# Two decoder layers on eight cores: full-array gating bias and state space output, gating weights loaded first, six PSUM banks for the mixers, a shaken order

## What was changed

The gating bias was a matmul of 8 rows against 8 rows; it becomes one over all 128 rows, the other 120 being zeros. The state space output wrote two halves of 64 output partitions, each from 64 columns of weights; now each matmul has 128 columns of weights, of which 64 are zeros (the tiles are laid out as x, 0, x), and the four of a pair accumulate. The matrix of ones becomes a column of ones read with a step of zero. In blocks 1 to 3 the gating weights are issued ahead of the values'. Trunk tiles take banks 5 to 0 only, and the first block's scores lose the pair 0-1. The urgency of each segment gets a random term within plus or minus 3 us, from a fixed seed.

```diff
+SEED, SHAKE = 48, 3.0
...
-        urge[x] = (r[0], n) if isinstance(r, tuple) else (0, -way[x] + r)
+        urge[x] = (r[0], n) if isinstance(r, tuple) else (0, -way[x] + r + jolt[x])
...
-M1 = [7, 6, 5, 4, 3, 2, 1, 0]
+M1 = [5, 4, 3, 2, 1, 0]
...
-            self.sbk = [4, 2, 0] if first else [4, 2]
+            self.sbk = [4, 2] if first else [4, 2]
...
             else:
+                load_a(b, B)
+                yield
                 load_v(b, B)
-                load_a(b, B)
                 yield
...
-    gbs = R3[96:104, :]
+    gz = sb("gz", [128, 128], BF16)
+    gbs = gz[96:104, :]
...
-                e.run(e.matmul(ps[:, k, 0:256], gbs, cB[96:104, CB_HEAD:CB_HEAD + 4].unsqueeze(2).to_broadcast([8, 4, 64]), start=True, stop=False))
+                e.run(e.matmul(ps[:, k, 0:256], gz[:], cB[:, CB_HEAD:CB_HEAD + 4].unsqueeze(2).to_broadcast([128, 4, 64]), start=True, stop=False))
...
+                if s:
+                    e.wait_ge(*e.at('v', b, 7))          # act_c, ahead of mixC
...
+    pair = lambda ap, g, r: ap.rearrange("p g x d -> p g (x d)")[:, g, r * 64:r * 64 + 128]
...
                 for hh in range(4):
-                    o = ps[(hh % 2) * 64:(hh % 2 + 1) * 64, k, (hh // 2) * 128:(hh // 2 + 1) * 128]
-                    e.run(e.matmul(o, xdt[:, hh * 64:(hh + 1) * 64], MT[:, hh * 128:(hh + 1) * 128], start=True, stop=False))
-                    i = e.run(e.matmul(o, Sbf[:, hh * 64:(hh + 1) * 64], Cdec[:, hh * 128:(hh + 1) * 128], start=False, stop=True))
+                    g, r = hh // 2, hh % 2
+                    o = ps[:, k, g * 128:(g + 1) * 128]
+                    e.run(e.matmul(o, pair(xdt, g, r), MT[:, hh * 128:(hh + 1) * 128], start=(r == 0), stop=False))
+                    i = e.run(e.matmul(o, pair(Sbf[:], g, r), Cdec[:, hh * 128:(hh + 1) * 128], start=False, stop=(r == 1)))
...
+            for k, tiles in enumerate(B.sets):
+                set_free(e, B, b, k)
+                e.run(e.memset(tiles[4][:, :, 1, :], 0.0)).then_inc(*e.mark('xz', b, k))
```

More of the change, by code:

```diff
@@ L248, in segments, with urgency @@
     return out
-def urgency(parts, ranks, urge):
+def urgency(parts, ranks, urge, shake):
     maker, nexts, left, way = {}, {}, {}, {}
@@ L266, in urgency @@
                     left[p] = left.get(p, 0) + 1
+    jolt = {(e, k, n): shake() for e in ENGS for k, segs in enumerate(parts[e]) for n in range(len(segs))}
     todo = [x for x in left if left[x] == 0]
@@ L281, in urgency, with rehearse @@
                 todo.append(p)
-def rehearse(streams):
+def rehearse(streams, seed=None):
     plan = Plan()
@@ L291, in rehearse @@
         parts[e] = [segments(e, fn) for rank, fn in streams[e]]
-    urgency(parts, ranks, urge)
+    seed = SEED if seed is None else seed
+    dice = np.random.RandomState(seed)
+    urgency(parts, ranks, urge, lambda: dice.uniform(-SHAKE, SHAKE) if seed else 0.0)
     heads = {e: [None] * len(parts[e]) for e in ENGS}
@@ L522 @@
 FB = [0, 1, 2, 3, 4, 5, 6, 7]
-M1 = [7, 6, 5, 4, 3, 2, 1, 0]
+M1 = [5, 4, 3, 2, 1, 0]
+FIRST_M1 = [5, 4, 3, 2, 1, 0]
 def att_tiles(S, hd):
@@ L596, in build @@
     cB = sb("cB", [128, NCB], BF16)
-    onesb = sb("onesb", [128, 128], BF16)
+    ones2 = sb("ones", [128, 2], BF16)
     colp = sb("colp", [128, NCOLP], F32)
@@ L601, in build @@
     wsTm = sb("wsTm", [128, 4, 128], BF16)
-    dtp = sb("dtp", [128, 6, 32], F32)
+    dtp = sb("dtp", [128, 5, 32], F32)
     atm3 = tp[:, 1024:1024 + 384].bitcast(F32)
     R3 = sb("R3", [128, 128], BF16)
-    gbs = R3[96:104, :]
+    gz = sb("gz", [128, 128], BF16)
+    gbs = gz[96:104, :]
     hist = sb("hist", [128, 2, 16], F32)
@@ L610, in build @@
     Sst = sb("Sst", [128, 256], F32)
-    Sbf = sb("Sbf", [128, 256], BF16)
+    Sbf = sb("Sbf", [128, 2, 3, 64], BF16)
     ps = es.enter_context(nc.psum_tensor("ps", [128, 8, 512], F32))
@@ L617, in build @@
     bd32b = cB[:, CB_BD32:CB_BD32 + 128]
+    onesb = ones2[:, 0:1].to_broadcast([128, 128])
     Uf = cF[:, CF_U:CF_U + 128]
@@ L621, in build @@
     lo64, hi64 = slice(0, 64), slice(64, 128)
+    ends = lambda ap: ap[:, :, 0:3:2, :]
+    gr = lambda ap, n: ap.rearrange("p (g r) -> p g r", g=2).unsqueeze(3).to_broadcast([128, 2, 2, n])
+    quad = lambda ap: ap.rearrange("p (g r d) -> p g r d", g=2, r=2)
+    pair = lambda ap, g, r: ap.rearrange("p g x d -> p g (x d)")[:, g, r * 64:r * 64 + 128]
     h4 = lambda ap: ap.rearrange("p (h d) -> p h d", h=4)
@@ L625, in build @@
     Ab = small[:, 8:12]
-    dtr, dtm, dt8, atm, acs, dte = [dtp[:, k, :] for k in range(6)]
+    dtr, dtm, dt8, atm, acs = [dtp[:, k, :] for k in range(5)]
+    dte = dtm
     def view(buf, off, shape, dt):
@@ L638, in __init__ @@
             self.m2 = [0, 1, 2, 3, 4, 5] if first else [5, 4, 3, 2]
-            self.sbk = [4, 2, 0] if first else [4, 2]
+            self.sbk = [4, 2] if first else [4, 2]
+            self.m1 = FIRST_M1 if first else M1
             self.wV = view(mt, 10 * KB, [8, 260], BF16)
@@ L665, in __init__ @@
                 self.sets.append((q.alloc([512], F32), q.alloc([512], F32), q.alloc([512], BF16), q.alloc([512], BF16),
-                                  q.alloc([256], BF16), q.alloc([256], BF16), q.alloc([256], BF16)))
+                                  q.alloc([2, 3, 64], BF16), q.alloc([256], BF16), q.alloc([256], BF16)))
             q = Bump(xr, r0 + 8 * KB, r0 + 12 * KB) if first else Bump(wx, 0, 8 * KB)
@@ L921, in dve_param @@
     def dve_param(e):
-        e.run(e.memset(onesb[:], 1.0)).then_inc(*e.mark('ones', 0))
+        e.run(e.memset(ones2[:], 1.0)).then_inc(*e.mark('ones', 0))
         e.run(e.memset(neghalf, -0.5)).then_inc(*e.mark('const', 0))
         e.run(e.memset(vb[:, :, :, 64:65], 1.0)).then_inc(*e.mark('const', 1))
+        e.run(e.memset(gz[:], 0.0)).then_inc(*e.mark('const', 2))
         yield
@@ L959, in dve_param @@
             e.wait_ge(*e.at('gf', li, 3))
+            e.wait_ge(*e.at('const', 2))
             e.run(e.scalar_tensor_tensor(gbs, gf, cF[96:104, CF_M4 + 1:CF_M4 + 2], gh, ALU.mult, ALU.add)).then_inc(*e.mark('gf', li, 4))
@@ L1038, in pe_n1 @@
             for s in range(2):
-                o = ps[:, e.take(('n1', b, s), M1, freed=[('n1l', b, s)]), :]
+                o = ps[:, e.take(('n1', b, s), B.m1, freed=[('n1l', b, s)]), :]
                 for w in e.given('n1', b, s):
@@ L1043, in pe_n1 @@
                     e.wait_ge(*e.at('n1p' if n1_on_pool(b, c) else 'n1a', b, s, c))
-                    e.run(e.matmul(o, onesb[:], B.nsq[c % 2], start=c == 0, stop=c == 7)).then_inc(*e.mark('n1m', b, s, c))
+                    e.run(e.matmul(o, onesb, B.nsq[c % 2], start=c == 0, stop=c == 7)).then_inc(*e.mark('n1m', b, s, c))
                     yield
@@ L1074, in pe_v @@
                 s, tl = tok(t)
-                k = e.take(('v', b, t), M1, freed=[('va' if t % 2 else 'dtr', b, t)])
+                k = e.take(('v', b, t), B.m1, freed=[('va' if t % 2 else 'dtr', b, t)])
                 for w in e.given('v', b, t):
@@ L1083, in pe_v @@
             e.wait_ge(*e.at('cf', 0))
-            k = e.take(('dt', b), M1, freed=[('dte', b)])
+            k = e.take(('dt', b), B.m1, freed=[('dte', b)])
             for w in e.given('dt', b):
@@ L1158, in pe_a @@
                 s, tl = tok(t)
-                k = e.take(('pa', b, t), M1, freed=[('ag', b, t)])
+                k = e.take(('pa', b, t), B.m1, freed=[('ag', b, t)])
                 for w in e.given('pa', b, t):
@@ L1173, in pe_g @@
                 vnb, yab = B.abuf[t % B.na][2:4]
-                k = e.take(('pg', b, t), M1, freed=[('mixA', b, t)])
+                k = e.take(('pg', b, t), B.m1, freed=[('mixA', b, t)])
                 for w in e.given('pg', b, t):
@@ L1273, in pe_c @@
             for s, cc in C_ORDER:
-                k = e.take(('pc', b, s, cc), M1, freed=[('pcx', b, s, cc)])
+                k = e.take(('pc', b, s, cc), B.m1, freed=[('pcx', b, s, cc)])
                 for w in e.given('pc', b, s, cc):
@@ L1281, in pe_c @@
                 yield
-                k = e.take(('cw', b, s, cc), M1, freed=[('mixC', b, s, cc)])
+                k = e.take(('cw', b, s, cc), B.m1, freed=[('mixC', b, s, cc)])
                 for w in e.given('cw', b, s, cc):
@@ L1382, in z @@
             def z(s, zc):
-                k = e.take(('z', b, s, zc), M1, freed=[('zs', b, s, zc)])
+                k = e.take(('z', b, s, zc), B.m1, freed=[('zs', b, s, zc)])
                 for w in e.given('z', b, s, zc):
@@ L1394, in proj @@
                 wp, col = (B.wB1, 256 + cb * 128) if cb < 2 else (B.wB2, (cb - 2) * 128)
-                k = e.take(('bp', b, s, cb), M1, freed=[('ci', b, s, cb)])
+                k = e.take(('bp', b, s, cb), B.m1, freed=[('ci', b, s, cb)])
                 for w in e.given('bp', b, s, cb):
@@ L1406, in conv @@
                 ci = B.cin[cb % 2]
-                k = e.take(('cv', b, s, cb), M1, freed=[('cu', b, s, cb)])
+                k = e.take(('cv', b, s, cb), B.m1, freed=[('cu', b, s, cb)])
```

(27 more changed lines are left out.)

## The program it belongs to

```python
for i in range(2):
    h = rms_norm(x, norm1_w[i])
    pa, pb, pc, pd = split(h @ w_in[i])       # 512, 1028, 256, 768 columns
    ya = gmlp_mixer(pa, ...)                  # A: gelu, norm of v, u * (tril(ws) @ v + bs) in chunks
    yb = ssd_mixer(pb, ...)                   # B: conv, then y = (C B * decay) @ (x dt) + C @ state
    yc = pool_mixer(pc, ...)                  # C: trailing means of 2, 4, 8, 16
    yd = diff_attn_mixer(pd, ...)             # D: differential attention with ALiBi
    x = x + concat(ya, yb, yc, yd) @ w_out[i]
    h = rms_norm(x, norm2_w[i])
    x = x + (silu(h @ wg[i]) * (h @ wu[i])) @ wd[i]
```

## Baseline

| what | value |
|---|---|
| median of 3 runs | 1792.19 us (1787.82 to 1792.22) |
| profiled execution | 1793.57 us, span of its slowest core 1792.0 us |
| spans of the eight cores | 1768.4 to 1792.0 us |
| TensorE busy | 1644.8 us, 92% of the span |
| VectorE / ScalarE / GpSimd busy | 60% / 45% / 35% |
| chain that ended last | TensorE 80%, VectorE 7%, DMA 5%, GpSimd 4%, ScalarE 3% |
| granted TensorE clock, mean | 0.961 |
| TensorE busy and granted clock, 90 to 180 us | 63.8 of 90 us, 0.81 |
| the same, 180 to 270 us | 70.9 of 90 us, 0.71 |
| the same, 1260 to 1350 us | 89.5 of 90 us, 1.00 |

### Profiler output for the unedited kernel

How to read it: one execution, slowest core, us unless ns; L and a number is a source line. 1 busy time by engine, 2 the same in 40 slices (tenths; PEclk the granted TensorE clock), 3 DMA queues, 4 the chain that set the end, 5 groups by cost and what they waited for, 6 DMA issues and landing times.

```text
span 1792.0 us, 25229 instructions; the slowest of 8 cores (1768.4 to 1792.0 us)
## 1 busy us (share of the span) xinstructions
PE 1644.8 (92%) x9954; PEld 765.9 (43%) x10140; DVE 1070.3 (60%) x1975; ACT 814.9 (45%) x1226; POOL 621.6 (35%) x835
## 2 busy tenths in 40 slices
PE   3886687999999999989999999799999999999998
PEld 1442333444444444443444444444444444444443
DVE  2797437876653345677856547577676333755555
ACT  1656733344368772323355663323445887211110
POOL 2467843543323322125333543034442333100000
PEclk8997598999999999999999999899999999999999
DMA  8501966142473106980423707941425600964433
GB/s 150 79 1 21 204 114 88 22 71 28 67 130 71 13 1 154 169 122 1 71 37 58 141 1 127 214 71 24 71 36 83 119 2 6 230 106 71 71 48 106
DMA packets 123477, 143.29 MB, mean 80 GB/s; under 512 B 9168, under 2 KB 91616, under 8 KB 123360
## 3 DMA queue, kind: packets, MB, share of 16 engines
q0 software_dynamic: 100912, 99.07, 37.9%
q1 hardware_dynamic: 22448, 42.60, 7.3%
HBM read 223.95 MB, written 16.78 MB: 134 GB/s over the span
## 4 chain that ended last, share of the span: by engine, by line
PE 80%; DVE 7%; DMA 5%; POOL 4%; ACT 3%; issue 2%; DVEq 0%; SPq 0%; ACTq 0%; POOLq 0%
PE ps L2045 31%; PE ps L2025 16%; PE ps L1061 13%; PE ps L1945 6%; PE ps L1846 4%; PE ps L1801 4%; DMA s_mix<-w_in 4%; PE ps L1414 2%; DVE s_hT L1968 1%; DVE s_hT L1053 1%; DMA s_x<-w_in 1%; PE ps L2008 1%; DVE s_x L2096 1%; POOL s_small L1241 0%; PE ps L1570 0%
## 5 line engine op out<-in xcount | busy, mean ns | idle before, releaser
L2045 PE MATMUL ps<-s_hT,s_ring 128*128 128x512 bf16 x2724 | 652.2, 381 | 14.4 <-DVE s_x L2096 3.6
L2045 PEld LDWEIGHTS ps<-s_hT,s_ring 128*128 128x128 bf16 x2816 | 262.8, 98 | 311.3 <-issue 17.2
L2025 PE MATMUL ps<-s_act,s_ring 128*128 128x512 bf16 x1367 | 328.4, 379 | 5.4 <-DVE s_act L2086 2.5
L2096 DVE TENSOR_TENSOR s_x<-s_x,ps 128x512 f32<-128x512 f32 x384 | 253.9, 684 | 80.7 <-PE ps L2025 78.3
L2071 ACT ACTIVATE s_sg<-ps 128x512 f32<-128x512 f32 x176 | 104.9, 597 | 354.6 <-PE ps L2045 350.9
L2080 DVE SCALAR_TENSOR_TENSOR s_sg<-s_sg,ps 128x512 f32<-128x512 f32 x176 | 120.7, 686 | 210.4 <-ACT s_sg L2071 209.8
L2025 PEld LDWEIGHTS ps<-s_act,s_ring 128*128 128x128 bf16 x1408 | 130.3, 98 | 150.9 <-DVE s_act L2086 4.5
L1061 PE MATMUL ps<-s_hT,s_x 128*128 128x512 bf16 x752 | 179.6, 386 | 11.2 <-DMA s_x<-w_in 10.4
L2086 DVE SCALAR_TENSOR_TENSOR s_act<-s_sg,ps 128x512 bf16<-128x512 f32 x176 | 120.7, 686 | 71.3 <-PE ps L2045 70.0
L1061 PEld LDWEIGHTS ps<-s_hT,s_x 128*128 128x128 bf16 x768 | 75.0, 99 | 101.4 <-issue 14.2
L1801 PE MATMUL ps<-s_x,s_k 32*128 32x512 bf16 (+3 forms) x668 | 103.9, 348 | 6.2 <-ACT s_x L1818 1.7
(11 more groups left out here) (286 smaller groups left out, 2395.8 us busy)
## 6 DMA issues: line engine op xcount, KB each, us to landing
s_ring<-ffn_w_gate POOLq DMA_DIRECT2D x20, 1024.0 KB, 14.1
s_ring<-ffn_w_up POOLq DMA_DIRECT2D x20, 1024.0 KB, 11.0
s_ring<-ffn_w_down POOLq DMA_DIRECT2D x20, 1024.0 KB, 9.2
s_x<-w_in POOLq DMA_DIRECT2D x12, 1024.0 KB, 17.9
s_x<-xT SPq DMA_DIRECT2D x8, 1024.0 KB, 14.7
xspill<-s_x SPq DMA_DIRECT2D x8, 1024.0 KB, 16.2
s_x<-xspill SPq DMA_DIRECT2D x8, 1024.0 KB, 14.2
out<-s_x SPq DMA_DIRECT2D x32, 256.0 KB, 4.7
```

The costliest lines, as they stand in the source:

```text
L2025: i = e.run(e.matmul(ps[:, k, :], wd[:, jb, c * 128:(c + 1) * 128], actr[:, a % NACT, :], start=(jb == 0), stop=(jb == n - 1)))
L2045: i = e.run(e.matmul(ps[:, k, :], wt[:, c, jb * 128:(jb + 1) * 128], hT[:, S // 2, s, c, :], start=c == 0, stop=c == 7))
L2096: e.run(e.tensor_tensor(x, x, ps[:, e.bank('dn', f, g, S, c), :], ALU.add)).then_inc(*e.mark('xa', f, g, S, c))
```

## Measured

The edit saved 1.7% of the run time.

The change makes the kernel faster by 1.7%: 1760.12 us median (1759.08 us the fastest) against 1791.88 us of the kernel before, a ratio of 0.9826 with a 95% interval of 0.9807 to 0.9845.

What follows compares the result with a forecast made beforehand. The prediction took TensorE to bound the kernel, busy for 92% of the span. It summed 1792.2 - 13 - 4 - 1 + 2 = 1776 and forecast 1777 us, with a range of 1760 to 1796.

Steps and rivals of the forecast that it cites:

- shaken priorities: Random term on segment urgency: moves single segments, either way, by a few us; no entry in the sum.
- Gating weights first: Three block boundaries: gating weights issued earlier fill part of TensorE's 27.0 us wait; half taken, 13 us gain.
- The gating bias: 32 bias matmuls of 8 rows: about 0.10 us lost beside each, twice at most; 4 us gain.
- state space output: State space output matmuls: their number stays, the change of width is worth about 1 us gain.
- Six banks and one score pair less: First block's trunk, without feed forward work to fill in: some overlap lost, 2 us back.
- worst case: First block, short of banks, loses 10 us, weights still arrive late, shaken order adds waits: 1800 us.

## Looking back

### Why the prediction was right in direction and wrong in size

**The main cause is the order of the instructions that one particular seed of the random term gives.** With the random term alone, put into the kernel before with a seed picked for the finish that the rehearsal planned, the time fell from 1789.5 to 1768.6 us. With everything of the change but the random term it stayed at 1787.5 us, 0.9987 of the kernel before. And with another seed, picked by nothing, all else of the change kept, it was 1803.5 us, some of it through a lower clock on part of the cores. The prediction gave the shaken priorities a few microseconds either way and left them out of its sum; that is the step that failed. In its place the runs show 20.9 us for the random term alone and 27.8 us for it on top of the rest (1787.5 to 1759.7 us). The sum foresaw 1777 us, 15 us less than before, and the gain was 31.8 us.

**The direction was right by luck.** The terms that the sum did hold, 16 us of gain in all, came to 2.0 us when they stood without the random term, and that isn't resolved from nothing. What made the kernel faster is the term that was left out. Why seed 48 was taken for the kernel after isn't on record, and that a planned finish tells good orders from bad ones on the chip wasn't tested either.

**Why a few microseconds of priority are worth 20 us or more.** TensorE runs its matmuls in one fixed order, and so do the other engines, so a segment that is picked a little earlier delays or frees whole chains. The prediction thought of single segments moved by a few microseconds; what the random term moves is the idle time of all the gaps in which TensorE has no filling work. Before, TensorE stood idle for 88.3 us in the first 360 us and for 34.5 us in the rest of the time (means over six cores); after, for 72.8 and 33.8 us. With the random term alone it was 76.2 and 29.1 us. Against the kernel before, the gain sits where the trace had shown the most room: the first block's trunk, 45.3 us idle between 90 and 270 us on the slowest core at a clock of 0.76, and the step to the second block. Against the same kernel without the random term it sits elsewhere: 6.6 us of idle time in the first 360 us, 15.0 us behind them, and 11.7 us of busy time (means over six cores). So no single gap makes a good order. Which moved segment does what wasn't followed further.

**The clock pays a second time, and the prediction had no term for it.** On the slowest cores the granted clock of 90 to 270 us rose from 0.76 to 0.83, of 0 to 90 us from 0.92 to 0.98, and of 270 to 360 us from 0.95 to 1.00. The granted clock moves between 1.2 and 2.4 GHz, and a mean of 0.76 is time spent at both. The busy times times what the clock lacked of full speed are 40.5 us before (54.0 x 0.08 + 134.7 x 0.24 + 76.2 x 0.05) and 25.5 us after (56.1 x 0.02 + 143.4 x 0.17), 15 us less by this estimate. TensorE's busy time fell by 11.9 us in fact. So of the 33.9 us between the two slowest cores about a third is busy time, which the clock accounts for, and two thirds are idle time; by the means over six cores it is 10.9 of 27.1 us. That denser work brings the higher clock isn't shown as a rule. Without the random term the idle time of the first 360 us fell too, from 88.3 to 79.4 us, and the clock of 90 to 270 us rose to 0.81, yet the busy time of the whole span stayed (1655.1 and 1655.9 us). And with the other seed, four cores had a clock of 0.81 between 270 and 360 us with TensorE busy for 88.4 to 89.0 of the 90 us, and the other four 1.00 with 86.0 to 86.5 us.

**Gating weights first: the wait was cut, and the time did not follow.** This was the largest term of the sum: 13 us, half of 27.0 us of waiting for new weights, put down to three block boundaries. The reading was off. On that core 8.3 of the 27.0 us stood at 38.5 us, in the load of the first block, which the change leaves alone, and 18.7 us at two boundaries; the mean over the eight cores was 11.7 us at the boundaries. The loads did start earlier, at 254.3 instead of 288.6 us at the first boundary, and the waits at the boundaries fell to 4.6 us on the slowest core and 1.8 us in the mean, but on all cores a wait of 7.5 to 7.6 us for VectorE came in at the second. Without the random term they fell as far, to 2.1 us in the mean, and the kernel took 1787.5 us: no gain. With the values' weights loaded first again and the order laid out anew they were gone altogether, and the kernel took 1764.1 us, 4.5 us above the kernel after, and not resolved from it. With the same late load in the unchanged order it took 1781.7 us, since sixteen gating matmuls then waited 19.7 us at the third block boundary with the feed forward matmuls behind them. A load order and an instruction order have to fit each other; either of the two fits works here.

**The gating bias: right in size; the state space output: nothing.** The prediction foresaw 4 us from 0.10 us lost beside each 8-row matmul, once or twice for 32 of them. It is twice: in the same order of instructions, the time from the matmul ahead of the bias to the one behind it is 0.52 us with 8 rows and 0.33 us with 128 where nothing else holds them up, 5.2 us over the 32 tiles. With the narrow forms put back in that order the kernel took 1763.4 us against 1759.7, a difference that its own spread (1763.4 to 1771.0 us) doesn't resolve. The Trainium skill, "TensorEngine Tiling (Array Packing)", section "Key Properties", says that changing the tiling mode drains the engine; the 0.10 us lost on either side of the 8-row matmul fits that, though no row of the trace names the mode. The state space output, foreseen at 1 us, gained nothing: its eight matmuls take 0.66 us from the one ahead to the one behind in either form.

**Six banks and one score pair less: the loss foreseen in the first block wasn't seen.** The prediction added 2 us, and 10 us in its worst case. Without the random term, but with six banks, the first block's last output projection matmul ended at 261.9 us where the kernel before had 260.8, and TensorE's idle time in the first 360 us was even less, 79.4 against 88.3 us. It gave this back later, 48.8 us idle behind the first 360 us against 34.5, 12.0 us of it between 1480 and 1600 us on the slowest core, around the end of the last trunk, where no feed forward matmuls were left to fill in. The banks weren't tried alone, so what they are worth in a given order stays open, as does whether the 8.9 us between the kernel after and the random term alone (1759.7 and 1768.6 us) are owed to the other parts or to a luckier draw.

### What to carry to other kernels

Where engines run fixed, generated orders, every edit to the generator draws a new order, and here two draws with all else equal differed by 44 us (1759.7 and 1803.5 us), about 21 us of it on cores at a like clock, while all the deliberate parts together were worth 2.0 us in the order that they got by themselves, and the matmul forms 3.7 us in an unchanged one. An unchanged order can also overrate a part: it put 22.0 us on a load order that costs 4.5 us or less where the order may follow it. So judge a part of a change both in an unchanged order and over several orders before believing its gain or loss. And place a wait before counting on it: part of the waiting read off a whole-span sum stood where the change does nothing. And look for the gain of an order in the stretches where the bottleneck engine has nothing to fill its gaps with: there both the idle time and the clock give it back.

### What the runs showed that was not expected

- The late gating weights cost 22.0 us in one order and at most a few in another, for the same load, the same bytes and the same matmuls. A wait listed at 4.6 us grew to 19.7 us because what could fill it was placed behind.
- One order ran in two ways on the cores of one execution: with a granted clock of 0.81 from 270 to 360 us four cores took 1792.9 to 1806.1 us, with 1.00 the other four took 1768.1 to 1781.3 us.
- The weights waited for at the block boundaries fell from 11.7 to 2.1 us (means over the cores) without any gain in time, while an order with 5.9 us of such waits was 20.9 us faster.
- The forms with 128 rows and 128 columns, half or more of them zeros, cost TensorE nothing over the narrow ones. One bias matmul shows 0.27 us against 0.28 us in the records and saves 0.10 us on either side; the eight output matmuls take 0.66 us either way.
